# Unread products in TensorE's waits, other banks for the up products, function tables loaded by hand, and one weight split moved behind a norm

**Trace summary.** One profiled execution on the slowest core, in us unless ns is written; L12 is line 12 of the kernel. 1 busy time (PEld: TensorE's weight loads), 2 busy tenths in 40 slices (PEclk: granted clock), 3 DMA queues, 4 the chain that ended last, 5 costly groups with the idle time before them and its releaser, 6 DMA issues.

```text
span 1778.3 us, 23912 instructions
## 1 busy us (share of the span) xinstructions
PE 1665.3 (94%) x9420; PEld 1448.6 (81%) x9420; DVE 1232.3 (69%) x1203; ACT 979.4 (55%) x1053; POOL 93.0 (5%) x96
## 2 busy tenths in 40 slices
PE   6988999899889999999999999999879999989998
PEld 5866999798877878787887878787759989969997
DVE  4973544555468878788888888788777478565554
ACT  3333434455357767777776767777664542344443
POOL 2000000000043000000000000002001000000000
PEclk9998999999979999999999999999999999989999
DMA  8404554533029898989989898989984300035550
GB/s 317 154 1 189 190 190 166 189 143 143 29 106 389 343 366 324 389 345 365 388 337 382 344 366 335 387 328 390 381 314 150 146 13 1 2 142 190 189 189 25
DMA packets 35446, 415.15 MB, mean 233 GB/s; under 512 B 4328, under 2 KB 4624, under 8 KB 9776
## 3 DMA queue, kind: packets, MB, share of 16 engines
q1 hardware_dynamic: 32144, 403.64, 59.3%
q0 software_dynamic: 3232, 10.53, 2.0%
HBM read 405.74 MB, written 8.42 MB: 233 GB/s over the span
## 4 chain that ended last, share of the span: by engine, by line
PE 72%; DMA 10%; DVE 8%; ACT 6%; issue 3%; SPq 0%; DVEq 0%; ACTq 0%
PE ps L1928 19%; PE ps L1930 18%; PE ps L1929 18%; DMA raw<-in_ws 10%; ACT wh L982 4%; DVE wl L987 3%; PE ps L1986 3%; PE ps L2417 2%; PE ps L2002 2%; PE ps L2087 2%; PE ps L2405 1%; DMA ring<-in_ws 1%; PE ps L788 1%; PE ps L2238 1%; PE ps L2016 0%
## 5 line engine op out<-in xcount | busy, mean ns | idle before, releaser
L987 DVE TENSOR_TENSOR wl<-raw,wh 128x2048 fp32r<-128x2048 f32 x266 | 607.7, 2292 | 134.8 <-ACT wh L982 133.0
L982 ACT ACTIVATE wh<-raw 128x2048 fp32r<-128x2048 f32 x264 | 504.5, 1917 | 203.4 <-PE ps L1930 80.2
L1928 PE MATMUL ps<-wh,f_r 128*128 128x512 f32 (+1 forms) x1200 | 465.5, 388 | 30.9 <-DVE f_r L1830 20.3
L1929 PE MATMUL ps<-wl,f_r 128*128 128x512 f32 (+1 forms) x1200 | 456.9, 381 | 0.0
L1930 PE MATMUL ps<-wh,f_r 128*128 128x512 f32 (+1 forms) x1136 | 432.4, 381 | 0.0
L1928 PEld LDWEIGHTS ps<-wh,f_r 128*128 128x128 f32 x1200 | 227.5, 190 | 81.8 <-DVE wl L987 38.9
L1929 PEld LDWEIGHTS ps<-wl,f_r 128*128 128x128 f32 x1200 | 228.2, 190 | 40.9
L1930 PEld LDWEIGHTS ps<-wh,f_r 128*128 128x128 f32 x1136 | 215.6, 190 | 41.3
L1928 PE MATMUL ps<-ht_t_r,wh 128*128 128x256 f32 x832 | 238.8, 287 | 7.6 <-DVEq L748 3.1
L1929 PE MATMUL ps<-h_t_r,wh 128*128 128x256 f32 x832 | 237.8, 286 | 0.0
L1930 PE MATMUL ps<-ht_t_r,wl 128*128 128x256 f32 x832 | 237.5, 286 | 0.0
(11 more groups left out here) (434 smaller groups left out, 1919.4 us busy)
## 6 DMA issues: line engine op xcount, KB each, us to landing
raw<-in_ws SPq DMA_DIRECT2D x169, 2048.0 KB, 8.8
raw<-in_ws SPq DMA_DIRECT2D x25, 1024.0 KB, 5.2
ring<-in_ws SPq DMA_DIRECT2D x6, 2048.0 KB, 11.3
items<-big SPq DMA_DIRECT2D x8, 512.0 KB, 12.1
gb<-in_gains SPq DMA_DIRECT2D x5, 512.0 KB, 8.5
items<-wl POOLq DMA_DIRECT2D x4, 512.0 KB, 12.9
x_t<-in_x SPq DMA_DIRECT2D x1, 1024.0 KB, 5.1
tokens<-h_t POOLq DMA_DIRECT2D x2, 512.0 KB, 3.0
```

Of the source, the lines that this page charges most:

```text
L982: nc.scalar.activation(half_of(wh, h % SPLIT), raw_half(h % HALVES), ACT.Copy).then_inc(S("high"), 1)
L987: nc.vector.tensor_tensor(half_of(wl, h % SPLIT), raw_half(h % HALVES), half_of(wh, h % SPLIT).bitcast(F32), ALU.subtract).then_inc(S("spl ...
L1928: first = nc.tensor.matmul(bank, xh, h, start=start, stop=False)
L1929: nc.tensor.matmul(bank, xh, l, start=False, stop=False)
```

**Old kernel.**

| | us |
|---|---|
| median of 3 runs | 1782.03 |
| lowest and highest run | 1776.64, 1787.71 |
| the profiled execution's own time | 1780.17 |
| its span in the profile | 1778.3 |
| TensorE products busy | 1665.3 (94%) |
| VectorE busy | 1232.3 (69%) |
| ScalarE busy | 979.4 (55%) |
| chain that ended last | PE 72%, DMA 10%, DVE 8%, ACT 6%, issue 3% |
| mean granted TensorE clock | 0.971 |

**Computes.**

```python
def rms_norm(x, g):
    return x * rsqrt(mean(x * x, -1) + EPS) * g

# first block
x = x + conformer_conv(rms_norm(x, mix_norm[0]), ...)           # norm 0
x = x + (silu(h @ w_gate) * (h @ w_up)) @ w_down                # norm 1: h = rms_norm(x, ffn_norm[0])
x = x + forgetting_attention(h @ w_q, shared k, v, ...) @ w_o   # norm 2: two gains, for q and for k and v
x = x + moe_swiglu(h, router_w, router_b, ...)                  # norm 3: two of 8 experts for each token
x = rms_norm(x, final_norm)                                     # norm 4
# second block
h = rms_norm(x, pre_mix_norm)                                   # norm 5
x = x + rms_norm(concat(moba_attention, gated_deltanet) @ w_out, post_mix_norm)
h = rms_norm(x, pre_mlp_norm)                                   # norm 7
x = x + rms_norm(square(relu(h @ w_up)) @ w_down, post_mlp_norm)
```

**Change tried.**

`keep_busy` issues n products of the identity with 512 columns of constants into a bank that a later stage overwrites; nothing reads them. It is called ahead of the transposes of norms 1, 2, 3, 5 and 7, ahead of the first products behind norms 1, 2 and 7, and twice in the routing behind norm 3. `table_for` is a ScalarE activation of one element that nothing reads; it uses a function of a given table. The up products of the first feed-forward stage move on by one bank, those of the last by three. In the first feed-forward stage the last weight split is left out of the loop and made behind norm 2's copies.

```diff
--- before.py
+++ after.py
@@ -255,7 +255,7 @@
         plan_four(pre, "wout")
         plan_norm(pre, 1)
         for i in range(FT):
-            pre.add_at(("ff", i), i % 4)
+            pre.add_at(("ff", i), (i + 1) % 4)
         for tt in range(TT):
             for c in range(2):
                 pre.add_at(("ffd", tt, c), 4 + 2 * tt + c)
@@ -333,7 +333,7 @@
             post.add(("og", tt))
         plan_norm(post, 7)
         for i in range(FT2 // 2):
-            post.add_at(("up", i), i % 4)
+            post.add_at(("up", i), (i + 3) % 4)
         for tt in range(TT):
             for c in range(2):
                 post.add_at(("mlp", tt, c), 4 + 2 * tt + c)
@@ -499,7 +499,7 @@
                 return NATIVE + h // 2, h % 2
             return NATIVE + N_FFN + (h - FFN_HALVES) // 2, (h - FFN_HALVES) % 2
 
-        todo = {"high_pre": 0, "low_pre": 0, "half_pre": 0, "high_post": 2, "low_post": 2, "half_post": 0}
+        todo = {"high_pre": 0, "low_pre": 0, "half_pre": 0, "high_post": 2, "low_post": 2, "half_post": 0, "tables": 0}
 
         def count(name):
             todo[name] += 1
@@ -687,8 +687,15 @@
             nc.gpsimd.memset(GTP, 0.0).then_inc(S("pad"), 1)
 
 
+        def table_for(act, function):
+
+            at = 496 + count("tables")
+            nc.scalar.activation(mid[0:1, at:at + 1], cst[0:1, 0:1], function)
+
         def norm_act(act, B, u, ready, order, gains):
 
+            if u in (1, 2, 3, 4):
+                table_for(act, ACT.Sqrt)
             for tt in range(TT):
                 act.wait_ge(S(ready), 16 if u == 0 else tt + 1)
                 nc.scalar.activation(H[:, tt, :], X[:, tt, :], ACT.Square, scale=D ** -0.5,
@@ -873,6 +880,7 @@
 
         def ffn_act(act):
 
+            table_for(act, ACT.Silu)
             for s in range(FT // 2):
                 for i in (2 * s, 2 * s + 1):
                     bank = filled(act, pre, ("ff", i))
@@ -881,7 +889,7 @@
                     b, k = pre.at[("ff", i)]
                     act.wait_ge(pre.free[b], k + 1)
                     nc.scalar.activation(ATH[:, s % 2, i % 2, :], PRF[:, i % 2, 0:SEQ], ACT.Copy).then_inc(S("f_ath"), 1)
-                if s:
+                if 0 < s < FT // 2 - 1:
                     high_pre(act)
 
         def ffn_dve(dve):
@@ -1125,6 +1137,7 @@
             act.wait_ge(S("ld_vec"), 16)
             norm_act(act, pre, 0, "ld_x", 0, [("mix0", HT)])
             act.wait_ge(S("ld_const"), 16)
+            table_for(act, ACT.Sigmoid)
             per = -(-len(DIAG) // DC)
             for i in range(DC):
                 bank = filled(act, pre, ("gate", i))
@@ -1166,6 +1180,7 @@
             ffn_act(act)
 
             norm_act(act, pre, 2, "x_ffn", 2, [("mix1", HTQ), ("kv", HTK)])
+            high_pre(act)
             act.wait_ge(S("pad"), 2)
             high_pre(act)
             for n in range(4):
@@ -1192,6 +1207,7 @@
             for tt in range(TT):
                 act.wait_ge(S("h_ready"), 7 + tt)
                 nc.scalar.activation(GH_[:, tt, :], H[:, tt, :], ACT.Copy).then_inc(S("tok_high"), 1)
+            table_for(act, ACT.Exp)
             act.wait_ge(S("gap"), 1)
             nc.scalar.activation(rt[:, 60:62], rt[:, 58:60], ACT.Exp).then_inc(S("gap_exp"), 1)
             act.wait_ge(S("ld_e0"), 16)
@@ -1223,7 +1239,7 @@
                         high_part(act, i, h)
 
 
-                nc.scalar.activation(mid[0:1, 508:509], cst[0:1, 0:1], ACT.Silu).then_inc(S("e_table"), 1)
+                table_for(act, ACT.Silu)
                 high(2)
                 act.wait_ge(S("y_out"), i * 16 + 1)
                 for c in range(2):
@@ -1767,7 +1783,7 @@
             add_four(dve, pre, "ffd", "x_ffn", None)
 
             norm_dve(dve, ch, pre, 2, 2, [("mix1", HTQ), ("kv", HTK)])
-            for n in range(5):
+            for n in range(6):
                 low_pre(dve)
             for n in range(4):
                 keys_dve(dve, pre, "k", n)
@@ -1913,6 +1929,19 @@
             def used(sem="used"):
                 assert not owed
                 owed.append(sem)
+
+            def keep_busy(B, name, n, used=False):
+
+                if used:
+                    b, k = B.at[name]
+                    pe.wait_ge(B.free[b], k + 1)
+                    bank = ps[b]
+                else:
+                    bank = opened(pe, B, name)
+                for k in range(n):
+                    ins = nc.tensor.matmul(bank[:, :], ident, cst[:, 0:512], start=True, stop=True)
+                    if k == 0:
+                        pay(ins)
 
             def half_unit_of(B):
 
@@ -2103,7 +2132,9 @@
             closed(pre, ("var",), ins)
             token_tiles(pre, "wout", HT)
 
+            keep_busy(pre, ("T", 1, 0), 2)
             norm_pe(pe, pre, 1, 2)
+            keep_busy(pre, ("ffd", 0, 0), 1)
             for s in range(FT // 2):
                 for i in (2 * s, 2 * s + 1):
                     features(pre, ("ff", i), HT1, (lambda c: lows_ready(1, c)) if i == 0 else None)
@@ -2113,7 +2144,9 @@
             pe.wait_ge(S("f_at"), FT)
             down(pre, "ffd", FT // 2 - 1, FT // 2)
 
+            keep_busy(pre, ("T", 2, 0), 7)
             norm_pe(pe, pre, 2, 3)
+            keep_busy(pre, ("q", 0), 1)
             for n in range(4):
                 features(pre, ("q", n), HTQ, (lambda c: lows_ready(2, c, 0, 2)) if n == 0 else None)
             for n in range(4):
@@ -2147,6 +2180,7 @@
                             pe.wait_ge(pre.free[b], x + 1)
                     tokens(pre, [("wo", tt, c) for tt in range(TT)], HTK, 4 * k, k == 0, k == 1)
 
+            keep_busy(pre, ("T", 3, 0), 3)
             norm_pe(pe, pre, 3, 4)
             wr = nar[:, WR:WR + DC * EXPERTS].rearrange("p (c n) -> p c n", c=DC)
             bank = opened(pe, pre, ("logits",))
@@ -2157,6 +2191,7 @@
                     ins = nc.tensor.matmul(bank[:, tt * EXPERTS:(tt + 1) * EXPERTS], HT[:, c, tt * P:(tt + 1) * P], wr[:, c, :],
                                            start=(c == 0), stop=(c == DC - 1))
             closed(pre, ("logits",), ins)
+            keep_busy(pre, ("pos",), 4)
             pe.wait_ge(S("chosen"), 1)
             bank = opened(pe, pre, ("pos",))
             RT = rt[:, 128 + 80:144 + 80].rearrange("p (t e) -> p t e", t=TT)
@@ -2184,6 +2219,7 @@
                 ins.then_inc(S("e_misc"), 1)
 
 
+            keep_busy(pre, ("logits",), 2, True)
             for b in range(8):
                 pe.wait_ge(pre.free[b], pre.uses[b])
             pe.wait_ge(S("tok_low"), 2)
@@ -2289,6 +2325,7 @@
             bank = opened(pe, post, ("hk",))
             ins = nc.tensor.matmul(bank[0:GH, 0:HK], vec[0:BUCKETS, VEC["relb"]:VEC["relb"] + GH], g1[0:BUCKETS, 0:HK], start=True, stop=True)
             closed(post, ("hk",), ins)
+            keep_busy(post, ("T", 5, 0), 11)
             norm_pe(pe, post, 5, 5)
             for n in range(6):
                 features(post, ("g", n), HT1, (lambda c: lows_ready(5, c)) if n == 0 else None)
@@ -2504,7 +2541,9 @@
             for c in range(2):
                 tokens(post, [("mix", tt, c) for tt in range(TT)], MG, 0, False, True)
 
+            keep_busy(post, ("T", 7, 0), 6)
             norm_pe(pe, post, 7, 6)
+            keep_busy(post, ("mlp", 0, 0), 1)
             for s in range(FT2 // 2):
                 features(post, ("up", s), HT1, (lambda c: lows_ready(7, c)) if s == 0 else None)
                 if s:
```

**Forecast.** TensorE is busiest overall, but at each norm it stops and the norm's own chain sets the time. Terms of 5, 4.5, 5, 1 and 1.5 make about 17 us, less 1 for overrunning fillers: 1766 us, range 1756 to 1778.

**After the run.** The kernel now needs 1.0% less time.

| | before | changed |
|---|---|---|
| median, us | 1781.65 (4 runs) | 1763.64 (4 runs, 1759.71 to 1766.63) |
| the profiled execution's span, us | 1778.3 | 1761.8 |
| mean granted clock | 0.971 | 0.987 |

The ratio is 0.9898, 95% interval 0.9867 to 0.9929: 18 us less. Measured a second time, in another session, it was 0.9906 (0.9882 to 0.9930).

A forecast was written before the change was run, and what follows sets the result against it.

The forecast's parts named there:

- First norm: At the first changed norm: no bank wait saves 3.1 us, full clock about 2; 5 us in all.
- Last norm: At the last norm, taken to be of the same form as the first: 4.5 us saved.
- Routing: Gather at full clock about 3.5 us less, small products behind it and transposes before some 1.5: 5 us.
- Second norm: GpSimd's clearing moves with VectorE's scaling and the moved split makes the next product wait: 1 us saved.
- The step that the moved split would hold up the next product: At the second norm, the split moved behind the norm makes the next product wait; within that norm's 1 us.
- The tables: The function table load (1.28 us) leaves the path at three norms, but seven or eleven fillers hide most of it.
- The norm ahead of the second block: At the norm ahead of the second block: 1.5 us saved.
- the overrun for which 1 us was taken off: Over the whole sum of about 17 us: 1 us deducted for fillers that overrun.
- The way to the other side: Clock falls anyway; fillers take 1.8 us, delaying transposes up to 6 at norms two and five: 1785 us; slower 0.03.
- keeps its length: The experts' stage follows earlier and takes as long as before.

**Why the prediction was right in its sum, and where its steps missed.**

The main cause has two parts, each small against the scatter of the runs. The first is a bank. The up products were moved to banks that the transposes do not hold; with this alone the ratio was 0.9966 (0.9939 to 0.9992), and the stages of its trace are 7.4 us shorter. Behind the first changed norm the first product waited 0.96 us in place of 3.09. The second is the clock in the routing. With nine unread products there on top of the banks the ratio was 0.9935 (0.9916 to 0.9954). The two intervals overlap, so this part rests on the traces: the stretch from the third norm's wait to the first expert fell from 37.80 to 31.73 us, and its granted clock rose from 0.64 to 0.89. All the rest of the change gave the last 5.5 us (ratio 0.9906 for the whole beside it). The forecast was 1766 us, and 1763.64 was measured.

The windows of that stretch (busy us by engine, granted clock, DMA share, GB/s) with the banks alone, with the nine products as well, in the kernel before, and in the changed one:

```profile
490.38:528.18 37.80, 30.74 (x133) 28.13 (x133) 24.46 (x63) 20.21 (x24) 15.44 (x33) 0.64 0.23 85
489.73:521.46 31.73, 31.14 (x151) 23.28 (x150) 24.29 (x63) 20.00 (x25) 11.68 (x15) 0.89 0.23 85
495.99:530.49 34.50, 27.80 (x132) 25.18 (x133) 24.45 (x63) 20.11 (x25) 15.28 (x32) 0.70 0.24 93
486.47:516.54 30.07, 29.47 (x151) 21.57 (x150) 24.30 (x63) 19.31 (x23) 11.65 (x15) 0.94 0.24 88
```

Over all eight traces the time of three stages goes with the time that TensorE spent in them at the low clock:

| stage | us at the low clock: us that the stage took |
|---|---|
| norm 3 and routing | 3.4: 30.07, 30.10; 6.8: 31.71, 31.73; 20.5: 34.50; 23.9: 36.39; 27.3: 37.60, 37.80 |
| attention of the first block | none: 137.70, 137.74; 3.4 to 7.2: 139.33 to 139.42 |
| mixers of the second block | 17.1: 241.57; 19.1: 242.21, 242.92; 20.5: 243.39 to 243.75; 25.0: 245.66 |

The kernel before and the ones with the banks alone and with the tables alone have no unread products in the routing, and yet lie 3 us apart there. So what nine unread products are worth depends on the trace that they are set against.

Term by term, as the prediction had them, against the two traces:

- First norm, forecast 5 us: 4.7 (8.47 to 5.46 up to the first product, 188.88 to 187.16 in the stage behind it). The size held, its cause only in part: the unread products were said to keep the clock high there, but without any of them the stage is the same to 0.01 us, and the clock stays at 1.00. They save 0.6 us there when they stand alone. In all five traces with the banks moved no low stretch came there, and in all three with the old banks one did. Why is open: before, the low stretch began at 150.9 us, ahead of the bank wait (153.7 to 156.8), so that wait cannot have caused it; with the tables alone it began at 150.3. With the unread products alone, a low stretch began right at the end of the bank wait.
- Last norm, forecast 4.5: 3.0 (1.50 up to the first product, 1.53 in the stage), 2.7 of which the banks alone gave. The step that took it to be of the first norm's form was too large by half: the wait for the transposes' bank was 1.5 us there in the trace of before, not 3.1, as the view of TensorE's waits had it (us in total, times, longest us):

```profile
PE ps L1928 <- DVEq L746: 1.5, 1, 1.5
```

- Routing, forecast 5: 4.4 against the trace of before, 6.1 against the same kernel without the nine products. From its start to that of the next products the gather fell from 6.86 to 3.78 us, so 3.1 where 3.5 was forecast. The four unread products behind the logits were not free: the clock fell under them, from 496.1 to 499.5 us, they took 5.23 us (495.12 to 500.35), and the small products behind them, which place the chosen tokens, began 13.7 us behind the start of norm 3's wait, where they had begun 12.5 behind it before. VectorE had the choice of experts ready at 498.45 us, 1.7 before they began (500.19).
- Second norm, forecast 1: 1.5. The step that the moved split would hold up the next product failed: no stretch behind it grew (139.37 us with the split moved and no unread products, 139.33 before). The split gave something else, as far as two traces tell; it was not run alone. With one split less ahead of its additions VectorE was done with them earlier, so GpSimd's clearing began 0.9 us behind the last product where it had begun 2.1 behind it, and the wait for the transposes fell from 6.23 to 5.03 us without any unread products. With the tables alone it stayed at 6.23. The seven unread products run to 5.85 and so take most of that back. In the changed kernel the attention stage behind is also 1.6 us shorter, in both of its traces and in no other kernel: every other trace has a low stretch of 3.4 us in that stage, and these two have none; half of 3.4 is 1.7, an estimate that fits. No run tells which parts of the change keep it away.
- The tables: forecast to leave the path at three norms, with most of it hidden. They left it at one, norm 4 (1.60 to 0.32 us). At norm 3 the second half's addition ended the wait; at norm 2 GpSimd's clearing did, as forecast. The timeline of norm 2 of the changed kernel shows it:

```profile
340.18 1.06 ACT L701 ACTIVATE h_t<-x_t 128x1024 f32<-128x1024 f32 x1 [1.24 <-DVEq L814]
340.20 3.51 POOL L638 MEMSET big<- 128x4096 f32 x1 [317.16 <-DVEq L814]
340.23 0.16 DVE L760 RECIPROCAL ss<-ss 128x1 f32<-128x1 f32 x1
340.43 3.83 DVE L770 TENSOR_SCALAR h_t<-x_t,ss 128x1024 f32<-128x1024 f32 x1
...
344.36 0.75 DVE L770 TENSOR_SCALAR h_t<-x_t,ss 128x1024 f32<-128x1024 f32 x1
```

The same scaling takes 3.83 us beside the clearing and 0.75 just behind it. The page "SBUF — State Buffer" of the Trainium skill, section "SBUF: two separate sides", says that VectorE, in some of its modes, and GpSimd take turns at a shared port pair, and that the later one is blocked for the whole instruction of the other; the trace agrees, since 3.83 us is about what was left of the clearing (3.28) plus a scaling of its own.
- The norm ahead of the second block, forecast 1.5: 0.6. With tables and no unread products that stretch took 12.57 us, with the eleven products 13.16: they outlast the wait, and cost 0.6 us. Filling there cost time; this is the overrun for which 1 us was taken off. The mixers' stage behind it then took 2.2 us more than before (241.57 to 243.75); in three kernels with the same code in that stage (the one before, the banks alone, the banks with the routing's products) it took 241.57, 242.92 and 245.66 us, in the order of their time at the low clock (the table above), so this is not the change's by anything that the runs show.
- Not in the sum: 1.7 us ahead of norm 1, where the trace of before has a low stretch of 3.4 us at 120.2 us; three kernels with the same code up to there (the banks alone, the unread products alone, the banks with the routing's) were 1.0 to 1.5 us shorter too, so most of this is not the change's.

The terms of the forecast came to 14.2 us (4.7 + 3.0 + 4.4 + 1.5 + 0.6) where 17 was forecast; 1.7 ahead of norm 1, 1.6 in the attention and 1.1 in the experts came on top, and 2.2 in the mixers went off it. That makes 16.4 of the 16.5 us between the two spans. So the total was nearer than its terms, and that is luck: the stages that the sum did not have gave 2.2 us, and without them 14.2 us stood against the 16 of the forecast.

The way to the other side, unread products at 1.8 us each that delay the transposes by up to 6 us, did not come: the seven at the second norm took 6.01 us and the eleven at the fifth 9.64, 0.86 to 0.88 each, and only the four behind the router's logits met the low clock.

That the experts' stage "keeps its length" held between the two traces (794.49 and 793.39), but it is the loosest number here: with the same code in the loop it took 786.22 us without the unread products and 793.39 with them. That does not make it their price: with the banks alone, which has no unread products either, it took 793.82. Both traces with the tables and no unread products have 786 to 787, which no run explains; the tables alone, ratio 0.9977 (0.9951 to 1.0003), are not shown to give 7 us. The median time from issue to landing of the 2 MB weight transfers, over the whole kernel, was 8.7 us against 9.2, and 8.8 before. Outside the experts, dropping all the unread products cost 6.7 us (975.1 against 968.4), while the ratios (0.9931 without them, 0.9906 and 0.9898 with them) differ by 0.25 to 0.33%, about 5. Whether an earlier start is paid back in part in the experts' stage, whose transfers keep the DMA engines busy for 0.94 of the stretch, is not settled.

**What to carry to other kernels.**

Where a product waits for a bank that an earlier stage's readers still hold, give it another bank first: it cost nothing here, and gave about as much as nine unread products did. Fill TensorE's waits only where real work at half clock follows on the path, and make the filling shorter than the wait by what the low clock would add, since each such product took 0.86 us at the high level and 1.3 where the clock was low for a part of it. Before pricing a filled wait from one trace, compare a second of the same code: the clock's low stretches move from trace to trace. Before moving a table load out of a chain, look at what ends the same wait beside it: at two norms of three, the 1.28 us were covered by another engine's work.

**What the runs showed of the hardware.**

- An idle TensorE of 1.95 us ahead of the transposes of norm 1 was followed by a low stretch of 10.2 us in the trace of before (from 150.9 us), and by none with the banks alone, with the same 1.95 us. The page "TensorE: Matmul & The Clock Gate" of the Trainium skill, section "What's actually happening", says that the clock has two levels, and that how busy the engine has been decides between them; every low stretch here is at 0.50 and every other at 1.00, so the traces agree on the levels. The same wait does not always bring the fall, so one trace is a weak ground for the worth of filling one.
- By the mean granted clock, 2 x (1 - 0.971) x 1778.3 gives 103 us at the low level before, and 2 x (1 - 0.987) x 1761.8 gives 46 after. Only 16.5 us came back, where half of those 57 would be 28: part of the low time lay where TensorE waited anyway, as at norm 2 before, where the low stretch from 348.9 us began 3.0 us ahead of the transposes (351.93).
- The load of a function table took 1.28 us, and the root behind it began at once: load at 347.40, root at 348.70 in the trace of before. The page "ScalarE: Activation LUTs" of the Trainium skill, section "What ACT_TABLE_LOAD costs", adds a drain of about 1.38 us to each switch; no such time stands around the load in this trace, and the measurement decides.
